# A decoder step in three parts of tokens: the first part gets three tiles of 128 and the second two

### What is the reference?

```
z = rms_norm(x, g_mix)
rq, rk, rv, aq, ak, av, ga, gb = split(z @ w_in)
r_out = rms_norm(retention(rq, rk, rv))          # chunks of 128 tokens, state carried on
a_out = rms_norm(diff_attention(aq, ak, av))     # causal
m = sigmoid(ga) * (r_out @ w_br_ret) + sigmoid(gb) * (a_out @ w_br_att)
h = x + m @ w_out
z2 = rms_norm(h, g_ffn)
# peer: per token 8 heads pick 16 of 16384 experts each (product keys, two top-16 of 128)
act = gelu(sum(expert_u[ids] * z2)) * softmax(top_s)
y = rms_norm(h + sum(act * expert_v[ids]), g_final)
```

### What does the change do?

FIRST is the number of tiles in part A, LT the tile with which part C begins. With FIRST = 3, A has the tiles 0 to 2 and B the tiles 3 and 4. C, and which tokens are looked up, stay.

```diff
-FIRST, LT = 2, 5
+FIRST, LT = 3, 5
```

### What does the profiler show before the change?

How to read it: one execution, slowest core, us unless ns; L and a number is a source line. 1 busy time by engine, 2 the same in 40 slices (tenths; PEclk the granted TensorE clock), 3 DMA queues, 4 the chain that set the end, 5 groups by cost and what they waited for, 6 DMA issues and landing times. The chain is left out here.

```text
span 3891.8 us, 31999 instructions
## 1 busy us (share of the span) xinstructions
PE 3163.6 (81%) x10192; PEld 1842.5 (47%) x10192; DVE 2610.0 (67%) x5466; ACT 755.4 (19%) x1794; POOL 1233.0 (32%) x1030
## 2 busy tenths in 40 slices
PE   8798297489773976766998466999999999989995
PEld 4386253255441532422544264555555555555553
DVE  2304754887595627812757995787878887878886
ACT  1101111442211203500222053111111111111111
POOL 0001312344242213200432463444444434444442
PEclk9799598569896987667999788999999999999997
DMA  4243635779743446554985049999999999999996
GB/s 151 75 157 130 231 145 216 304 273 410 289 141 122 178 160 237 195 174 136 376 320 192 20 108 240 410 408 410 413 408 408 413 408 416 410 405 416 404 409 251
DMA packets 328715, 1067.37 MB, mean 274 GB/s; under 512 B 127442, under 2 KB 154722, under 8 KB 242146
## 3 DMA queue, kind: packets, MB, share of 16 engines
q0 software_dynamic: 95728, 687.91, 44.3%
q1 hardware_dynamic: 227426, 368.98, 26.8%
q10 hardware_dynamic: 5392, 8.42, 0.6%
HBM read 1015.95 MB, written 49.27 MB: 274 GB/s over the span
## 5 line engine op out<-in xcount | busy, mean ns | idle before, releaser
L255 POOL DMA_INDIRECT lk_rows<-in_expert_uv,lk_ids x640 | 953.2, 1489 | 1942.2 <-DVE lk_sums L296 1843.9
L265 DVE SCALAR_TENSOR_TENSOR lk_rows<-lk_rows,lk_z_rows 128x1024 f32<-128x1024 f32 x648 | 779.6, 1221 | 222.6 <-DMA lk_rows<-in_expert_uv,lk_ids 216.9
L296 DVE SCALAR_TENSOR_TENSOR lk_sums<-lk_rows,lk_weights,lk_sums 128x1024 f32<-128x1024 f32 x647 | 830.3, 1283 | 38.3 <-DVE lk_sums L296 1.4
L2096 PE MATMUL ps<-ex_a,ex_v 128*128 128x384 f32 x2048 | 687.3, 496 | 65.8 <-DVE accT L2131 54.1
L2083 PE MATMUL ps<-zT_C,ex_u 128*128 128x384 f32 x2048 | 679.4, 493 | 55.8 <-DMA ex_u<-in_expert_uT 30.6
L2096 PEld LDWEIGHTS ps<-ex_a,ex_v 128*128 128x128 f32 x2048 | 395.0, 194 | 353.0 <-DVE accT L2131 67.5
L2083 PEld LDWEIGHTS ps<-zT_C,ex_u 128*128 128x128 f32 x2048 | 394.5, 193 | 335.4 <-issue 40.9
L273 ACT ACTIVATE lk_weights<-lk_weights 128x2 f32<-128x2 f32 x324 | 65.9, 203 | 1610.9 <-DVE lk_rows L265 1610.5
L2131 DVE TENSOR_TENSOR accT<-accT,ps 128x384 f32<-128x384 f32 x248 | 126.6, 548 | 81.5 <-PE ps L2096 81.5
L278 ACT ACTIVATE lk_weights<-lk_weights,lk_gates 128x1 f32<-128x1 f32 x640 | 153.5, 286 | 10.5
L576 PE MATMUL ps<-w_ret_C,zT_C 128*128 128x512 f32 (+1 forms) x256 | 113.8, 602 | 5.5 <-PEq L395 5.5
(11 more groups left out here) (579 smaller groups left out, 3866.6 us busy)
## 6 DMA issues: line engine op xcount, KB each, us to landing
ex_u<-in_expert_uT SPq DMA_DIRECT2D x128, 512.0 KB, 15.0
ex_v<-in_expert_v SPq DMA_DIRECT2D x128, 512.0 KB, 12.2
gate_scratch<-ga_stage SPq DMA_DIRECT2D x6, 4096.0 KB, 23.4
ex_gates<-gate_scratch SPq DMA_DIRECT2D x128, 192.0 KB, 8.7
w_merge_A<-in_w_merge SPq DMA_DIRECT2D x8, 1792.0 KB, 7.3
w_merge_B<-in_w_merge SPq DMA_DIRECT2D x8, 1792.0 KB, 11.9
w_merge_C<-in_w_merge SPq DMA_DIRECT2D x8, 1792.0 KB, 11.0
lk_rows<-in_expert_uv,lk_ids POOLq DMA_INDIRECT x640, 11.0
```

What stands on the lines that cost most here:

```text
L255: pool.indirect_dma_start(out=self.slot[:, s, :], out_offset=None, in_=self.a["expert_uv"], in_offset=bass.IndirectOffsetOnAxis(ap=index, ...
L265: self.nc.vector.scalar_tensor_tensor(out=u, in0=u, scalar=1.0, in1=self.z[:, t % 2, :], op0=ALU.mult, op1=ALU.mult, accum_out=self.w[:, t ...
L296: self.nc.vector.scalar_tensor_tensor(out=total, in0=v, scalar=w, in1=total, op0=ALU.mult, op1=ALU.add).then_inc(self.added, 1)
L2096: last = nc.tensor.matmul(ps[:, HB + m % FB, 0:DENSE], V[:, s, m * P:(m + 1) * P], A[:, s, :], start=(c == 0), stop=(c == GC - 1))
```

### How long did it take before?

| what | value |
|---|---|
| time, median of 3 (lowest to highest) | 3892.04 us (3886.37 to 3892.64) |
| profiled execution: time, span | 3893.55 us, 3891.8 us |
| busy: TensorE, VectorE, GpSimd, ScalarE | 81%, 67%, 32%, 19% |
| DMA moved, mean rate over the span | 1067.37 MB, 274 GB/s |
| first TensorE work of B's and of C's norm | 451.49 us, 1203.51 us |

### Faster or slower?

The kernel now needs 2.3% more time.

The changed kernel takes 3980.95 us (median of 4, 3977.84 to 3986.41) against 3892.34 us for the kernel before, run beside it: a ratio of 1.0227, 95% interval 1.0211 to 1.0243, or 88.6 us slower. In the profiled executions the spans are 3978.8 and 3891.8 us, 87.0 us apart. TensorE executes 10192 matmuls in both, and 640 gathers of prompt lookups are issued in both: nothing was added, work was only moved.

The account below looks back on a forecast made before the run. Transfers were taken to set the expert phase's pace, with TensorE close behind; ahead of it, TensorE or the lookups, by stage. 67 + 46 - 10 - 16 = 87 us slower, 3980 us, between 3950 and 4005.

Parts of the forecast that it names:

- The count of batches: Expert phase: 214 lookup batches instead of 201, as part B hosts 47 with two tiles instead of 60.
- The price of the batches: Expert phase: thirteen batches are 26 gathers, 27.3 MB, at 409 GB/s 67 us slower.
- nothing else there hides transfers: Expert phase: the reason given for putting all 67 us of added gathers on the path.
- A's merge: Merge in part A: eight steps, 102 us with two tiles, take 18.06 us each with three, about 46 us more.
- B's merge: Merge in part B: 21 hosted batches and weights need 144 us at 409 GB/s, against some 149 us now.
- the allowance: Merge in part B: 10 us allowed as the gain from one tile less.
- The other dense stages: Retention, projection, residual: TensorE paces both parts, same cost in either; routing grows in A by about what B loses.
- Attention and norm: Tile 2 moved to part A, without lookups: attention gives back about 12 us, norm some 4 us.
- The rival: TensorE limits the expert phase, added gathers free; B's merge falls to 102 us: about 3875 us; chance of faster 0.03.

### Why was the prediction right in its sum and wrong in three of its terms?

The main cause of the 88.6 us: with two tiles instead of three, part B hosts 47 lookup batches instead of 60, so 13 more are left to the expert phase, whose transfers were nearly full already (a DMA share of 0.99 over the phase) and which gets 57.7 us longer; and the dense work of one tile leaves a merge stage where it hid hosted lookups for one where it hides nothing, which costs the two merges 40.9 us. The small gains of attention and norm, 16.4 us, are all that comes back.

**The count of batches was right.** GpSimd issues 441 instructions in the expert phase where it issued 415, 26 more gathers. That this count alone, and not the moved tile, makes the phase longer was shown by the kernel before with two of three lookup batches taken out of B's merge steps: its tiles stayed put, its expert phase got 14 batches more and 63.0 us longer, and it took 3956.66 us.

**The price of the batches was mis-sized.** The prediction divided 27.3 MB by 409 GB/s and put 67 us on the path; the phase took 57.7 us more. The bytes were right; the rate was that of the middle of the phase, and its ends were not full. The middle, the start and the end of the phase, each in the kernel before and then in the changed one:

```profile
2500.00:3800.00 1300.00, 1226.04 (x3713) 714.41 (x3712) 1048.48 (x1446) 168.82 (x666) 538.62 (x372) 0.98 1.01 410
2500.00:3800.00 1300.00, 1194.37 (x3567) 692.80 (x3567) 1055.87 (x1448) 168.64 (x669) 550.92 (x380) 0.96 1.01 411
```

```profile
2407.90:2475.00 67.10, 67.05 (x199) 39.25 (x200) 43.53 (x58) 7.91 (x30) 25.76 (x19) 0.95 0.95 370
2436.70:2503.00 66.30, 63.96 (x192) 37.21 (x193) 47.29 (x64) 8.59 (x33) 25.02 (x17) 0.98 0.99 385
```

```profile
3780.00:3855.70 75.70, 60.33 (x179) 34.35 (x177) 53.94 (x77) 8.03 (x32) 26.14 (x24) 0.91 0.73 279
3866.00:3942.30 76.30, 57.69 (x173) 33.08 (x171) 57.60 (x80) 8.71 (x35) 27.75 (x26) 0.89 0.77 298
```

The last two figures of a row are the DMA share and the rate in GB/s. The middle ran at 410 and 411, but the start went from 370 to 385 and the end from 279 to 298: a part of the added bytes went into room at the ends, so that the mean over the phase rose from 402 to 404. Nor did the transfers act alone. With 26 of the phase's gathers left out of the changed kernel and their VectorE work kept, the phase gave back 46.0 us, not 57.7, and VectorE rose from 80% to 85% busy; with each lookup's dot product over half of the columns on top it gave back 62.0. With all gathers in place, the shorter dot products gave only 4.3 us in the phase. So "nothing else there hides transfers" was nearly true, and the step from a DMA share of 1.0 to the full price of every byte was not: in the phase TensorE is busy 91% and VectorE 81% of the time, and VectorE waits for gathered rows in most of the rest (166 of the 1200 us from 2500 to 3700). The Trainium skill says, in "Perfetto Trace Analysis", section "Identifying the Most-Contended Engine", that for DMA the HBM utilization is to be used instead of occupancy, because 16 DMA engines make occupancy misleading. The traces agree: the kernel before has a DMA share of 1.00 at 218 GB/s between 2300 and 2400 us, just ahead of the phase, and of 1.01 at 409 GB/s inside it.

**A's merge was right.** Predicted 46 us longer, by the 18.06 us that a step of three tiles took in B; measured 45.7 us (101.9 to 147.5).

**B's merge was right in mechanism, and the allowance too large.** The prediction worked out a floor of 144 us from the bytes of the 21 hosted batches and the weights, and then put 10 us into the sum where that floor leaves 5 of the 149. The stage went from 149.2 to 144.4 us, 4.8 less. The stretch that the prediction read, at a share of 0.91, begins 22 us ahead of the merge; the merge itself was at 0.95, and at 0.99 between 850 and 980 us, so there was even less room in it than was thought. That the lookups hold it at 144 us was shown by hosting one batch a step instead of three: the merge fell to 100.7 us. That it is their transfers, and not VectorE's own work, is read from the trace and was not separated by a run: over the merge the DMA share is 0.96 (0.99 between 940 and 1050 us), VectorE is busy 110.8 us, and it waits for one thing only of any size, gathered rows:

```profile
DVE lk_rows L265 <- DMA lk_rows<-in_expert_uv,lk_ids: 29.9, 16, 5.0
```

**The other dense stages were forecast to cancel, and one did not.** Retention, residual and routing did, to within 1.1 us each. The attention projection cost A 23.2 us and gave B back 19.2. The prediction said that TensorE paces it in both parts. In B it does not: after its last projection TensorE waits twice for VectorE, which does hosted lookups ahead of the last tile's rotation and again behind it (the second wait, put down to TensorE's sequencer, PEq, ends 0.4 us behind the last of their additions). The two waits in the kernel before, then in the changed one:

```profile
690.91 1.97 PE L831 MATMUL ps<-ident,apB_qk 128*128 128x128 f32 x8 [17.36 <-DVE apB_qk L861]
709.72 1.65 PE L960 MATMUL ps<-KT_B,qT_B 64*128 64x384 f32 x4 [16.84 <-PEq L756]
```

```profile
814.36 1.97 PE L831 MATMUL ps<-ident,apB_qk 128*128 128x128 f32 x8 [17.35 <-DVE apB_qk L861]
835.20 2.08 PE L960 MATMUL ps<-KT_B,qT_B 64*128 64x512 f32 x4 [18.87 <-PEq L756]
```

These 34 and 36 us are there with three tiles and with two, so they are not what a tile costs: the tile's own TensorE work is 21.5 us in either part (651.03 to 672.51 us in B before, 188.15 to 209.62 us in A after). What did not cancel is at the edges. The second wait in B grew by 2.0 us, as VectorE waited 2.4 us for the rows of its last lookup where it had waited 0.4; A's first 96 matmuls took 1.0 us longer and its end 0.7. That is most of the 4.1 us.

**Attention and norm were right**: 11.4 and 5.0 us back, where 12 and 4 had been forecast.

So it is luck that the sum of 87 us fits the measured 88.6 as closely as it does. Two errors met: 9 us too much for the expert phase, and 11 us too little for the stages ahead of it (5 in B's merge, 4 in the projection, the rest in small terms).

**The rival was wrong on both of its steps.** It had TensorE as the true limit of the expert phase and B's merge falling to 102 us. Leaving out 24.4 MB of gate loads, with every TensorE instruction kept, shortened the phase by 40.8 us; and B's merge falls to 101 us only when two of three of its lookup batches are taken out.

### What carries over to other kernels?

Where one stage hosts another's work, moving tiles moves hosting room too: count what each stage hosts before and after, and price what is left over in the stage that has to take it. A stage in which dense work and hosted transfers take equally long hides one of them; take dense work away from it and little gets shorter (4.8 us here), put that work where nothing is hosted and it is paid in full (45.7 us). Where the transfers are full and other engines stand close behind, price a byte at less than its full time: here those added, with their VectorE work, cost 86% of it (57.7 of 67 us) and those taken away gave back 69% (46.0 of 67 us). Read the rate besides the share, and the ends of a phase besides its middle.

### What did the runs show of the hardware?

Gathers of 128 rows of 8 KB with seven buffers, beside streams of 512 KB and 192 KB loads, held 404 GB/s over 1506 us; in the stretch from 2840 to 3240 us the rate was between 406 and 413 GB/s, whether 26 gathers or 124 gate loads were left out or not. A DMA share of 1.00 does not mean that rate. Just ahead of the phase, where the kernel before stores its gates, the DMA engines are as busy at about half of it:

```profile
2300.00:2400.00 100.00, 66.63 (x528) 62.61 (x528) 71.64 (x64) 62.45 (x34) 60.68 (x32) 0.88 1.00 218
```

There 84936 packets under 512 B carry nearly all of 21.8 MB. So the share says that the engines have transfers under way, and the rate tells how much these carry.
